# A two-layer trunk with attention and routed experts: stand-in products in PE's waits, small work moved to GpSimd, and interleaved attention heads

### What is the reference?

```python
# layer 0
x = x + short_conv_mixer(rms_norm(x, g_mix[0]), w_in, conv_w, w_out)
x = x + swiglu(rms_norm(x, g_ffn[0]), ffn_w_gu, ffn_w_down)          # D_FF = 2816
# layer 1
k, v = split(rms_norm(x, g_kv) @ w_kv)                                # 16 heads of 64
q = rms_norm(x, g_mix[1]) @ w_q
z = q @ k.T / 8 ; causal = s < t
suffix = reverse_cumsum(log_sigmoid(-z)) - log_sigmoid(-z)
x = x + (where(causal, exp(log_sigmoid(z) + suffix), 0) @ v) @ w_o
h = rms_norm(x, g_ffn[1])
gates = top2_softmax(h @ w_router)                                    # 8 experts
x = x + sum(gates[:, e] * swiglu(h, w_gu[e], w_down[e]) for e in range(8))
return rms_norm(x, g_final)
```

### Which lines change?

It has four parts. The input `x` is loaded first and in two column halves, with the small vectors on ScalarE's queue. PE gets stand-in products (`keep_warm`, `keep_warm_r`), whose results nobody reads, at places where it waits. In the router gap, zeroing and the overflow table move to GpSimd, and the exponentials and gates stand ahead of the conversion of the gathered tokens. In attention the products of the two heads alternate.

```diff
 # sync queue: x first, by column halves (the four small vectors now on ScalarE's queue)
-            for t in range(TT):
-                sp.dma_start(x[:, t], x_in[0, t * P:(t + 1) * P, :]).then_inc(x_in_s, 16)
+            for h in range(2):
+                sp.dma_start(x[:, :, 512 * h:512 * h + 512],
+                             x_in[0].rearrange("(t p) n -> p t n", p=P)[:, :, 512 * h:512 * h + 512]).then_inc(
+                    x_half_in[h], 16)
 # GpSimd
+            pool.wait_ge(z_done, KT)
+            pool.memset(onehotT[:, :, :].bitcast(F32), 0.0).then_inc(onehT_done, 1)
+            pool.wait_ge(s_done, KT)
+            pool.memset(y_hi.bitcast(F32), 0.0)
+            pool.memset(y_lo.bitcast(F32), 0.0).then_inc(yl_done, 1)
...
+            def sum8(to, rows):
+                pool.tensor_tensor(rows[:, :, 0:4], rows[:, :, 0:4], rows[:, :, 4:8], ALU.add)
+                pool.drain()
+                pool.tensor_tensor(rows[:, :, 0:2], rows[:, :, 0:2], rows[:, :, 2:4], ALU.add)
+                pool.drain()
+                pool.tensor_tensor(to, rows[:, :, 0:1], rows[:, :, 1:2], ALU.add)
+                pool.drain()
+            pool.wait_ge(gate_done, 1)
+            pool.wait_ge(tbl_done, 1)
...
+            pool.tensor_copy(table_i[:, 1:4], table[:, 1:4]).then_inc(rest_done, 1)
 # ScalarE
-            split(U_MOE + 2)
+            act.preload_act_table(ACT.Exp)
+            split(U_MOE + 2, halves=(0,))
+            act.wait_ge(nmax_done, 1)
+            for t in range(TT):
+                act.activation(expo[:, t], logits[:, t], ACT.Exp, bias=nmax[:, t:t + 1]).then_inc(expo_done, 1)
+            act.preload_act_table(ACT.Silu)
+            split(U_MOE + 2, halves=(1,))
...
-            act.preload_act_table(ACT.Silu)
-            act.activation(onehotT[:, 0, :], ident[:, :], ACT.Copy, scale=0.0)
-            act.activation(onehotT[:, 1, :], ident[:, :], ACT.Copy, scale=0.0).then_inc(onehT_done, 1)
 # VectorE
-            x_low(1)
             dve.tensor_reduce(ismax, logits, AX.X, ALU.max)
             dve.drain()
             dve.tensor_scalar(nmax, ismax, -1.0, None, ALU.mult).then_inc(nmax_done, 1)
+            x_low(1)
...
             split(U_MOE + 2, halves=(0,))
+            dve.wait_ge(expo_done, TT)
+            (score, den, rden and item_gate, as they stood further down before).then_inc(gate_done, 1)
...
             split(U_MOE + 2, halves=(1,))
-            (zeroing of y_hi and y_lo, the gates, and the whole overflow table up to rest_done)
...
+                        dve.wait_ge(rest_done, 1)      # item loop, ahead of one_hots(i + 1)
 # TensorE
+            def keep_warm(n):
+                for _ in range(n):
+                    pe.matmul(ps[:, 7, P:2 * P], ident[:, :], ident[:, :], start=True, stop=True)
+            def keep_warm_r(n):
+                for _ in range(n):
+                    pe.matmul(ps[:, 5, P:2 * P], before_r[:, :], ones_r[:, :], start=True, stop=True)
             pe.wait_ge(ident_done, 1)
+            keep_warm(6)
...
+            pe.wait_ge(vecT_done, 1)                   # after the first transposes of x
+            keep_warm(6)
...
 # scores(c): the order within a round
-                for h in range(2):   256-column product, 128-column product, mask product
+                for h in range(2):   256-column product
+                for h in range(2):   128-column product
+                for h in range(2):   mask product
 # weighted_values(c)
-                for h in range(2):   block 0, block 1
+                for b in range(2):   head 0, head 1
...
+            def last_of_w_o():
+                keep_warm_r(6)
+                transposes(3, 0)
...
             logits_of(0)
             transposes(3, 1)
+            keep_warm_r(3)
             logits_of(1)
+            keep_warm_r(20)
             pe.wait_ge(sel_done, 1)
             (position and count products)
+            keep_warm_r(12)
```

More of the change, by code:

```diff
@@ L243, in trunk @@
         half_used = sem("half_used")
-        x_in_s, vec_in, rw_in, gr_in, gf_in, out_s = (
-            sem("x_in"), sem("vec_in"), sem("rw_in"), sem("gr_in"), sem("gf_in"), sem("out_s"))
+        x_half_in = [sem("x_half_in0"), sem("x_half_in1")]
+        vec_in, rw_in, gr_in, gf_in, out_s = (
+            sem("vec_in"), sem("rw_in"), sem("gr_in"), sem("gf_in"), sem("out_s"))
         ident_done, const_done = sem("ident_done"), sem("const_done")
@@ L262, in trunk @@
         gx_done, xs_hi_done, xs_done = sem("gx_done"), sem("xs_hi_done"), sem("xs_done")
-        rw_done, xT_v, xT_a, count_ps, rest_done = (
-            sem("rw_done"), sem("xT_v"), sem("xT_a"), sem("count_ps"), sem("rest_done"))
+        rw_done, xT_v, xT_a, count_ps, rest_done, gate_done = (
+            sem("rw_done"), sem("xT_v"), sem("xT_a"), sem("count_ps"), sem("rest_done"), sem("gate_done"))
         logits_ps, nmax_done, expo_done, sel_done, pos_ps, tbl_done = (
@@ L418, in _ @@
                 pool.tensor_tensor(xq[:, t], x[:, t], g_row, ALU.mult).then_inc(gx_done, 1)
+            def sum8(to, rows):
[7 more added lines that the diff above has]
+            pool.wait_ge(tbl_done, 1)
+            pool.tensor_tensor(pair_gt[:, 0], over.unsqueeze(1).to_broadcast([P, NE, NE]), lower8, ALU.mult)
+            pool.drain()
+            sum8(overpos.unsqueeze(2), pair_gt[:, 0])
+            for k in range(3):
+                pool.tensor_scalar(scr8[:, k], overpos, float(k), None, ALU.is_equal)
+            pool.drain()
+            pool.tensor_tensor(overhot, scr8, over.unsqueeze(1).to_broadcast([P, 3, NE]), ALU.mult)
+            pool.drain()
+            for what, to, at in ((item_pos[:, :, 0:NE], item_pos, NE), (item_gate[:, :, 1:1 + NE], item_gate, NE + 1)):
+                for t in range(TT):
+                    pool.tensor_tensor(scr8, overhot, what[:, t].unsqueeze(1).to_broadcast([P, 3, NE]), ALU.mult)
+                    pool.drain()
+                    sum8(to[:, t, at:at + 3].unsqueeze(2), scr8)
+            pool.tensor_scalar(item_pos[:, :, NE:NE + 3], item_pos[:, :, NE:NE + 3], float(-P), None, ALU.add)
+            pool.tensor_tensor(scr8, overhot, iota[:, 0:NE].unsqueeze(1).to_broadcast([P, 3, NE]), ALU.mult)
+            pool.drain()
+            sum8(table[:, 1:4].unsqueeze(2), scr8)
+            pool.tensor_scalar(table[:, 1:4], table[:, 1:4], -1.0, 0.0, ALU.add, ALU.max)
+            pool.drain()
+            pool.tensor_copy(table_i[:, 1:4], table[:, 1:4]).then_inc(rest_done, 1)
         @block.scalar
@@ L460, in conv_high @@
                                ACT.Copy).then_inc(ch_done, 1)
+            row = 0
+            for src in (g_mix.rearrange("a (k p) -> (a k) p", p=P), g_ffn.rearrange("a (k p) -> (a k) p", p=P),
+                        g_kv.rearrange("(k p) -> k p", p=P), conv_w[0].rearrange("a (k p) -> (a k) p", p=P)):
+                n = src.shape[0]
+                act.dma_start(raw[row:row + n, 8 * UNIT:8 * UNIT + P], src).then_inc(vec_in, 16)
+                row += n
             for h in range(2):
@@ L467, in _ @@
             act.wait_ge(const_done, 1)
-            act.wait_ge(x_in_s, 16 * TT)
             for t in range(TT):
@@ L614, in _ @@
                 act.activation(hflat_hi[:, 512 * b:512 * b + 512], ps[:, 2 + b, :], ACT.Copy).then_inc(hh_done, 1)
[L615 to L618, removed]
             def gathered(item):
@@ L1006, in _ @@
             split(U_MOE + 2, halves=(0,))
+            dve.wait_ge(expo_done, TT)
+            dve.tensor_tensor(score, expo, sel, ALU.mult)
+            dve.drain()
+            dve.tensor_reduce(den, score, AX.X, ALU.add)
+            dve.drain()
+            dve.reciprocal(rden, den)
+            dve.drain()
+            for t in range(TT):
+                last = dve.tensor_scalar(item_gate[:, t, 1:1 + NE], score[:, t], rden[:, t:t + 1], None, ALU.mult)
+            last.then_inc(gate_done, 1)
             for b in range(2):
@@ L1011, in _ @@
             split(U_MOE + 2, halves=(1,))
[L1012 to L1045, removed]
             dve.wait_ge(tbl_done, 1)
@@ L1181, in act_transposes @@
                 last.then_inc(at_done, 1)
+            def keep_warm(n):
[4 more added lines that the diff above has]
+                    pe.matmul(ps[:, 5, P:2 * P], before_r[:, :], ones_r[:, :], start=True, stop=True)
             pe.wait_ge(ident_done, 1)
+            keep_warm(6)
             pe.wait_ge(vec_in, 64)
             pe.transpose(ps[:, 7, 0:64], vrows, ident[0:64, 0:64]).then_inc(vecT_ps, 1)
-            pe.wait_ge(x_in_s, 16 * TT)
-            for q in FIRST_QUARTERS:
+            for n, q in enumerate(FIRST_QUARTERS):
+                if n % 2 == 0:
+                    pe.wait_ge(x_half_in[n // 2], 16)
                 transpose_quarter(q)
+            pe.wait_ge(vecT_done, 1)
+            keep_warm(6)
             def win_step(r, first):
@@ L1308, in scores @@
                     pe.wait_ge(o_copied, c - 2)
+                rows = [slice(HD * h, HD * (h + 1)) for h in range(2)]
```

(20 more changed lines are left out.)

### Where does the old version spend its time?

How to read it: one execution, slowest core, us unless ns; L and a number is a source line. 1 busy time by engine, 2 the same in 40 slices (tenths; PEclk the granted TensorE clock), 3 DMA queues, 4 the chain that set the end, 5 groups by cost and what they waited for, 6 DMA issues and landing times.

```text
span 1252.4 us, 19183 instructions
## 1 busy us (share of the span) xinstructions
PE 1220.8 (97%) x5994; PEld 1017.0 (81%) x5994; DVE 1008.0 (80%) x1154; ACT 853.3 (68%) x1030; POOL 9.1 (1%) x28
## 2 busy tenths in 40 slices
PE   6999999999999889999999999999999999999996
PEld 6997888887988778888888888888888887887885
DVE  6776555556647579899899899989989989989987
ACT  5335444445546557887787787877878878878876
POOL 1000000000000100000000000000000000000000
PEclk9999999999999979999999999999999999999998
DMA  7763655576520689999999999999999999999980
GB/s 227 229 218 112 202 190 188 181 275 194 174 96 1 207 307 339 367 340 350 365 347 348 365 345 352 365 353 335 366 358 336 356 367 334 362 363 338 351 297 33
DMA packets 267393, 351.75 MB, mean 281 GB/s; under 512 B 11812, under 2 KB 238180, under 8 KB 267364
## 3 DMA queue, kind: packets, MB, share of 16 engines
q1 hardware_dynamic: 267364, 351.38, 82.6%
HBM read 350.29 MB, written 1.05 MB: 281 GB/s over the span
## 4 chain that ended last, share of the span: by engine, by line
PE 93%; DVE 3%; ACT 2%; issue 1%; DMA 0%; DVEq 0%; ACTq 0%; SPq 0%
PE ps L1084 28%; PE ps L1086 28%; PE ps L1085 28%; PE ps L1180 2%; PE ps L1415 1%; DVE wlo L675 1%; ACT whi L432 1%; PE ps L1441 1%; PE ps L1442 1%; PE ps L1406 1%; PE ps L1423 1%; PE ps L1161 1%; PE ps L1312 0%; PE ps L1327 0%; DMA x<-in_x 0%
## 5 line engine op out<-in xcount | busy, mean ns | idle before, releaser
L675 DVE TENSOR_TENSOR wlo<-raw,whi 128x1024 fp32r<-128x1024 f32 x664 | 795.1, 1222 | 161.0 <-ACT whi L432 138.2
L432 ACT ACTIVATE whi<-raw 128x1024 fp32r<-128x1024 f32 x664 | 696.2, 1060 | 260.7 <-PE ps L1086 254.1
L1084 PE MATMUL ps<-whi,hT_hi 128*128 128x512 f32 x912 | 365.4, 401 | 0.8 <-DVE hT_lo L707 0.8
L1086 PE MATMUL ps<-whi,hT_lo 128*128 128x512 f32 x912 | 357.6, 392 | 0.0
L1085 PE MATMUL ps<-wlo,hT_hi 128*128 128x512 f32 x912 | 356.7, 391 | 0.0
L1086 PEld LDWEIGHTS ps<-whi,hT_lo 128*128 128x128 f32 x912 | 172.0, 189 | 37.1
L1084 PEld LDWEIGHTS ps<-whi,hT_hi 128*128 128x128 f32 x912 | 172.1, 189 | 34.4 <-issue 0.8
L1085 PEld LDWEIGHTS ps<-wlo,hT_hi 128*128 128x128 f32 x912 | 172.5, 189 | 33.5
L1084 PE MATMUL ps<-whi,actT_hi 128*128 128x512 f32 x440 | 175.6, 399 | 0.0
L1086 PE MATMUL ps<-whi,actT_lo 128*128 128x512 f32 x440 | 172.0, 391 | 0.0
L1085 PE MATMUL ps<-wlo,actT_hi 128*128 128x512 f32 x440 | 171.4, 390 | 0.0
(11 more groups left out here) (200 smaller groups left out, 886.2 us busy)
## 6 DMA issues: line engine op xcount, KB each, us to landing
raw<-in_moe_w_gu SPq DMA_DIRECT2D x358, 512.0 KB, 5.8
raw<-in_moe_w_down SPq DMA_DIRECT2D x176, 512.0 KB, 5.7
raw<-in_ffn_w_gu SPq DMA_DIRECT2D x44, 512.0 KB, 4.7
raw<-in_a_w_in SPq DMA_DIRECT2D x24, 512.0 KB, 5.0
raw<-in_ffn_w_down SPq DMA_DIRECT2D x22, 512.0 KB, 3.8
raw<-in_w_kv SPq DMA_DIRECT2D x16, 512.0 KB, 9.7
raw<-in_a_w_out SPq DMA_DIRECT2D x8, 512.0 KB, 9.0
raw<-in_b_w_q SPq DMA_DIRECT2D x8, 512.0 KB, 4.2
```

Of the source, the lines that this page charges most:

```text
L432: act.activation(whi[:, ring(at)], slot(s)[:, h * HALF:(h + 1) * HALF], ACT.Copy).then_inc(hi_done, 1)
L675: dve.tensor_tensor(wlo[:, ring(at)], slot(s)[:, h * HALF:(h + 1) * HALF], whi[:, ring(at)], ALU.subtract).then_inc(lo_done, 1)
L1084: pe.matmul(to, left[0], right[0], start=first, stop=False, skip_group_check=True)
L1086: return pe.matmul(to, left[1], right[0], start=False, stop=last, skip_group_check=True)
```

### How long did it take before?

| | |
|---|---|
| time, median of 3 | 1254.36 us |
| time of the profiled execution | 1254.62 us |
| its span in the trace | 1252.4 us |
| PE busy | 1220.8 us (97%) |
| DVE busy | 1008.0 us (80%) |
| ACT busy | 853.3 us (68%) |
| POOL busy | 9.1 us (1%) |
| mean granted clock of TensorE | 0.987 |
| DMA | 351.75 MB, 281 GB/s over the span |
| attention rounds | about 357 to 405 us |
| router gap | about 426 to 462 us |
| item loop, eight items | about 98 us each, to 1241 us |

### Did it help?

About level: a run takes 0.46% less time than it did.

The changed kernel takes 1248.82 us (median of five runs, 1247.14 to 1249.04) against 1254.36 us before: a ratio of 0.9954, 95% interval 0.9936 to 0.9971. That is 5.5 us of gain where 13.4 were forecast, at the upper end of the predicted range of 1234 to 1249 us; to a change of under 0.5% the prediction had given a chance of 0.11.

What follows compares the result with a forecast made beforehand. PE was taken to bound nearly the whole span, with gains where it doesn't run at full rate: 1254.4 - 7.5 (router gap) - 4 (attention) - 2 (start) = 1240.9 us. Predicted 1241 us, range 1234 to 1249.

Steps and rivals of the forecast that it cites:

- 7.5 in the router gap: Router gap: held clock, earlier expert splits and a vanished wait together give 9 us, counted as 7.5.
- The stand-ins would hold the clock: Router gap: at the held clock the gather gives back 3.5 us, the products behind it 2, the last stretch 1.5.
- a fall of the clock in the logits products: Router gap: 8-column logits products stand between the stand-ins, the clock may still fall; 7.5 us counted instead of 9.
- The stand-ins lie in waits and cost nothing: Router gap: twenty stand-ins at an estimated 0.11 us each fit into the 2.4 us wait for sel_r.
- the strongest way to the other side: Clock falls in logits, stand-ins delay position products 3 us, heads don't overlap, GpSimd holds up DVE: 1257 us; no own chance.
- Splits of the expert's weights start about 8 us earlier and the 2.0 us wait goes: Router gap: table and zeroing leave DVE and ACT; splits start about 8 us earlier, the 2.0 us act_sb wait goes.
- Neighbouring heads overlap, 4 us: Attention: adjacent heads' score products overlap, about 0.8 us a pair, 6 over eight pairs; ScalarE and DVE latencies leave 4.
- The start gains 2 us: Start: PE waits 3.1 us for x; loading x first by column halves, small vectors on another queue, gains 2 us.

### Why was the prediction right in its direction and wrong in its size?

The forecast was 1241 us, a gain of 13.4 us, as the sum of 7.5 in the router gap, 4 in attention and 2 at the start. The change took 1248.8 us, a gain of 5.5. The main cause of the measured gain is the order of the heads: with that alone the kernel took 1249.2 us against 1253.5, a gain of 4.3. The three other parts together add about 1 us, since moving the small work off VectorE and ScalarE wins about 4 us (by difference), while the stand-ins of the router gap lose 2.0 (without them the changed kernel took 1246.0 us against 1253.5) and the start loses 0.8. The term that failed is that of the router gap: 7.5 us were forecast, and from the first transposes behind attention to the second item's gather the trace is 0.5 us shorter.

- **The stand-ins would hold the clock.** This is the step that failed: "if the stand-ins hold the clock, the gather gives back 3.5 us, the products behind it 2". They didn't hold it. The granted clock went from 2.4 to 1.2 GHz while the second logits products ran, at about 429.4 us, and stayed there until about 449.9 us although PE wasn't idle for a moment. The gather took 6.8 us where some 3.6 were forecast. The prediction filled PE's idle time with products of 128 columns and took only 1.5 us off for a fall of the clock in the logits products, though it named that fall. The Trainium skill ("TensorE: Matmul & The Clock Gate", What's actually happening) says that the default state is throttled, "and activity releases the throttle"; in this trace 17.8 us without idle time (429.4 to 447.2 us), made of products 8 and 128 columns wide, did not release it. With stand-ins of 512 columns, half as many and taking about the same time, the clock never fell, the gather took 3.7 us and the kernel 1239.8 us. That is close to the forecast 1241 us, but with other stand-ins than those predicted, and with attention and the start other than forecast. The trace before had the warning: during its gather PE was 7.24 of 7.5 us busy at a clock of 0.50.
- **The stand-ins lie in waits and cost nothing.** Right only at the full clock, where each takes 0.11 us. At half rate twenty took 4.5 us for the 2.4 us that VectorE needs, and twelve 2.8 us for 1.3. The way from the first transposes behind attention to the gather grew from 12.8 to 16.9 us. The prediction named this as the strongest way to the other side, at 3 us, and it came about, at 4.0 us against the kernel before and 3.9 against the changed kernel without the stand-ins. With the same code in the router gap and only the small vectors' load moved, the clock fell 2.4 us later and the way took 14.7 us, so the size of this loss isn't fixed.
- **Splits of the expert's weights start about 8 us earlier and the 2.0 us wait goes.** Right in kind: VectorE's third subtraction for the first item starts at 451.2 us instead of 457.7, 6.5 us earlier. The wait for the first item's activations is gone, and with it the second fall of the clock in the first item; from the gather to the second item's gather the kernel takes 90.8 us instead of 95.3. The same second fall stays away without the stand-ins, and is there with the heads' order alone (clock 0.67 from 458 to 466 us). GpSimd's table took 15.5 us (441.3 to 456.8 us), as estimated, and nobody waited for it.
- **Neighbouring heads overlap, 4 us.** Right, and the attention stretch gave 5.7 us, of which 1.7 came from something that the prediction didn't have. Both heads' scores of a round take 1.29 us in place of 2.3, 8.2 us less over eight rounds where 6 were counted; waits on VectorE grew from 0.5 to 4.7 us where 2 were taken off; that leaves 4.0. The rest is an estimated 1.7 us of the clock: in the kernel before it was at half rate from about 360.6 to 364.0 us, within attention and its neighbouring products, and with alternating heads it stayed up. That attention came out above its forecast was luck as far as this reasoning goes. The Trainium skill ("TensorE: Matmul & The Clock Gate", The mechanism) says that weights for another row group are loaded beneath a running product, so that tiles overlap; the trace agrees, as four passes take the 0.70 us of two. The order of the value products, on separate columns, changed nothing: they had overlapped already (0.81 us for the group before, 0.80 now).
- **The start gains 2 us.** Wrong in sign: it lost 0.8 us (over all traces the first score product starts at 357.3 to 357.8 us with the changed start, at 356.8 and 357.1 with the old one). The small vectors, moved to ScalarE's queue, were issued by 2.7 us but landed only at 7.8 us beside the large transfers, where they had been there at 3.8; PE waited for them with x at hand. And the step had a second fault: with the vectors back in front, x was transposed from 6.57 us on, and the first weight product still started at 13.6 us, because the first weights land at 11.2 us. Neither x nor the clock bounds the first microseconds then, but those weights and ScalarE's chain behind them. The stand-ins at the start did help the clock, and it won nothing: the first 256-column weight products took 0.28 us each from 13.9 us on, where they took 0.41 us until 15.6 us before, but ScalarE's second rounding of weights still came at 15.41 us instead of 14.59. Why the first weights come later than before, when ScalarE began on them at 10.5 us, stays open.

What isn't settled: whether the width of the stand-ins or the smaller share of weight loads keeps the clock, why with the narrow kinds it falls at different times, and whether the order of the heads is what kept it up in attention; no run separates these.

### What carries over to other kernels?

A stand-in product that is to hold TensorE's clock must be judged by the granted clock in the trace, not by PE's busy time: here narrow ones left it at half rate for 20 us and, running at half rate themselves, overran the wait that they were to fill; wide ones that took about the same time, ahead of and behind the narrow stretch, held it. A stretch that got shorter should be looked at for the clock too, before the whole gain is put down to the edit. Products with 64 contracted rows that belong to different halves of the array should stand next to each other in the order of issue: here they didn't overlap with one head's full-height mask product between them. Before a load is moved forward, look what lands last at that point; a small transfer that goes to another queue can arrive behind large ones issued at the same time.

### What did the runs show of the hardware?

- A busy PE can stay at 1.2 GHz: products 8 to 128 columns wide, back to back for 17.8 us, left the granted clock at 0.50. With no stand-ins or narrow ones behind the logits it came back 2.3 to 4.3 us after the first 512-column products behind the gather, and it stayed at 1.00 with 512-column stand-ins in both places.
- The clock can also fall while PE is busy with attention: in the kernel before it was at half rate from about 360.6 to 364.0 us, and came back among 256-column products.
- It can come back without products wider than 128 columns: with the small vectors loaded first it went from 0.50 to 1.00 at about 11.9 us, behind 3 us of float32 transposes and stand-ins of 128 columns.
- Four small transfers (4 to 12 KB) on ScalarE's queue, issued between 0.8 and 2.7 us beside 1 MB of x and the first weights on the other queue, took until 7.8 us to land.
- Small GpSimd operations stretch beside VectorE's large subtractions of weights. The same addition of the table took 0.22 us alone and 1.07 us beside a 1.22 us subtraction of VectorE, four more did likewise (1.07 to 1.24 us), and beside a 0.69 us subtraction with an operand in PSUM an addition kept its 0.19 us. In the timeline of GpSimd and VectorE of the changed kernel:

```profile
447.46 0.22 POOL L423 TENSOR_TENSOR small<-small 128x12 f32<-128x12 f32 x1
...
448.66 1.22 DVE L712 TENSOR_TENSOR wlo<-raw,whi 128x1024 fp32r<-128x1024 f32 x1
...
448.88 1.07 POOL L423 TENSOR_TENSOR small<-small 128x12 f32<-128x12 f32 x1
```
